# Issuing the last expert gathers of a PEER layer with a shorter queue

**Profiler page.** The page is one execution under the profiler, slowest core; times in us unless marked ns, Lnnn a source line. Parts: engine busy times, 40 slices in busy tenths (PEclk is TensorE's granted clock), DMA queues, the critical chain, the costliest instruction groups (busy, mean ns, idle before and its releaser), DMA issues.

```text
span 393.0 us, 3081 instructions; the slowest of 8 cores (390.2 to 393.0 us)
## 1 busy us (share of the span) xinstructions
PE 246.5 (63%) x969; PEld 95.9 (24%) x969; DVE 217.3 (55%) x438; ACT 105.9 (27%) x292; POOL 86.0 (22%) x92
## 2 busy tenths in 40 slices
PE   0528689999752973984427566574662555666963
PEld 0528585435210222442002001010100110000110
DVE  2779728878483213170398666973349733343352
ACT  1342203122300022232207222072220622222324
POOL 4024020000000000025114443136321253322500
PEclk9956688899985897799555855657555585555698
DMA  7999999999999999999999999999999999999991
GB/s 196 316 333 319 302 358 318 339 335 343 341 339 339 336 342 333 343 329 341 334 340 337 330 330 343 324 346 328 338 337 337 333 333 329 325 334 334 332 301 57
DMA packets 18133, 126.76 MB, mean 323 GB/s; under 512 B 2035, under 2 KB 2307, under 8 KB 3523
## 3 DMA queue, kind: packets, MB, share of 16 engines
q0 software_dynamic: 9648, 67.11, 50.7%
q1 hardware_dynamic: 8290, 59.30, 45.3%
q10 hardware_dynamic: 180, 0.16, 0.1%
HBM read 126.31 MB, written 0.26 MB: 322 GB/s over the span
## 4 chain that ended last, share of the span: by engine, by line
DMA 52%; PE 23%; DVE 13%; ACT 5%; issue 3%; POOL 2%; SPq 2%; POOLq 0%; DVEq 0%
DMA raw<-in_expert_uv,eidx 29%; PE bank L874 20%; DMA ring<-in_wstream 18%; DMA raw<-in_expert_uv,last_idx 5%; DVE mod L603 3%; DVE raw L851 2%; PE bank L924 2%; SPq L341 1%; POOL raw L407 1%; ACT wd L561 1%; POOL raw L417 1%; ACT L553 1%; ACT L539 1%; ACT wg L557 1%; DVE cand L819 1%
## 5 line engine op out<-in xcount | busy, mean ns | idle before, releaser
L874 PE MATMUL bank<-raw,wd 128*64 128x512 f32 x256 | 107.7, 953 | 87.1 <-ACT wd L561 84.3
L851 DVE SCALAR_TENSOR_TENSOR raw<-raw,xn2d 128x1024 f32<-128x1024 f32 x64 | 77.9, 1224 | 93.0 <-DMA raw<-in_expert_uv,eidx 89.8
L407 POOL DMA_INDIRECT raw<-in_expert_uv,eidx x61 | 65.4, 1072 | 236.9 <-DVE eidx L826 118.7
L603 DVE SCALAR_TENSOR_TENSOR mod<-ring,csm,mod 128x512 f32<-128x512 f32 (+1 forms) x64 | 66.0, 1031 | 10.8 <-DMA ring<-in_wstream 5.3
L874 PEld LDWEIGHTS bank<-raw,wd 128*64 128x64 f32 x256 | 19.2, 191 | 173.5 <-ACT wd L561 160.3
L553 ACT ACTIVATE gel<-actv 128x1 f32<-128x1 f32 x64 | 12.9, 201 | 136.3 <-DVE raw L851 136.3
L874 PE MATMUL bank<-ring,xw 128*64 128x512 f32 (+1 forms) x80 | 26.2, 695 | 1.2 <-DMA ring<-in_wstream 1.2
L561 ACT ACTIVATE wd<-keep,wg 128x64 f32<-128x64 f32 x64 | 22.2, 347 | 2.1
L557 ACT ACTIVATE wg<-gate,gel 128x1 f32<-128x1 f32 x64 | 18.8, 294 | 2.1
L874 PE MATMUL bank<-ring,xn2T 128*64 128x256 f32 x128 | 17.2, 430 | 0.7 <-ACT xn2T L521 0.7
L924 PE MATMUL bank<-latw,xa 128*128 128x160 f32 x64 | 13.4, 377 | 5.8 <-ACT xa L450 5.8
(11 more groups left out here) (192 smaller groups left out, 264.6 us busy)
## 6 DMA issues: line engine op xcount, KB each, us to landing
ring<-in_wstream SPq DMA_DIRECT2D x50, 1024.0 KB, 18.9
latw<-in_lat_w SPq DMA_DIRECT2D x2, 832.0 KB, 26.5
tab<-in_tab SPq DMA_DIRECT2D x1, 1571.5 KB, 37.2
xa<-in_xa SPq DMA_DIRECT2D x1, 1536.0 KB, 21.1
key_sb<-in_keys SPq DMA_DIRECT2D x1, 1024.0 KB, 24.9
raw<-in_expert_uv,eidx POOLq DMA_INDIRECT x61, 20.5
xa<-in_xa SPq DMA_DIRECT2D x1, 512.0 KB, 10.2
wkT<-in_k_upT SPq DMA_DIRECT2D x1, 256.0 KB, 34.5
```

The lines of the kernel that those rows point to most:

```text
L407: nc.gpsimd.indirect_dma_start(raw[:, n % NB].rearrange("p a d -> p (a d)"), None, expert_uv, index).then_inc(s_got[n % NB], 16)
L603: last = v.scalar_tensor_tensor(m, rows_in, csm[:, 2, k:k + 1], m, ALU.mult, ALU.add)
L851: v.scalar_tensor_tensor(raw[:, n % NB, 0, :], raw[:, n % NB, 0, :], 1.0, xn2d[:].rearrange("p e n -> p (e n)"), ALU.mult, ALU.mult, accum ...
L874: return nc.tensor.matmul(o, l, r, start=bool(first), stop=bool(last))
```

**Old kernel.**

| | us |
|---|---|
| time, median of 3 runs (lowest to highest) | 390.46 (389.28 to 391.18) |
| span of the profiled execution, slowest core | 393.0 |
| spans of the 8 cores in it | 390.2 to 393.0 |
| busy in it: PE, DVE, ACT, POOL | 246.5, 217.3, 105.9, 86.0 |
| bytes moved, mean rate | 126.76 MB, 323 GB/s |

**Task.**

```python
D_MODEL, SEQ, PEER_HEADS, PEER_KEYS, PEER_TOPK = 1024, 512, 8, 128, 16
def peer(xn, w_query, sub_keys1, sub_keys2, expert_u, expert_v):
    ...
    eidx = (jnp.take_along_axis(i1, ci // PEER_TOPK, axis=-1) * PEER_KEYS
            + jnp.take_along_axis(i2, ci % PEER_TOPK, axis=-1))
    gate = jax.nn.softmax(sc.astype(jnp.float32), axis=-1).astype(xn.dtype)
    ...
        act = jnp.einsum('cd,chkd->chk', xc, expert_u[ec])
        w = gc * jax.nn.gelu(act)
        return jnp.einsum('chk,chkd->cd', w, expert_v[ec])
    ...
def reference(...):
    ...
        y2 = peer(xn2, w_query[l], sub_keys1[l], sub_keys2[l], expert_u[l], expert_v[l])
        h = h + gate2 * rmsnorm(y2, g_post2[l])
```

**Change tried.** Three constants are added. The last fourteen whole tiles (n from 47 to 60) are issued once tile n - 4 is multiplied, not n - 8. The last four whole tiles (57 to 60) wait for the dot product of tile n - 3 as well. Of the six halves, a first one (u) waits until tile n - 4 is multiplied, and each pair in the order of issue also waits for a dot product: that of tile 58, of tile 59 and of tile 60. The buffers, the order of the gathers and all arithmetic stay.

```diff
--- before.py
+++ after.py
@@ -78,6 +78,9 @@
 FULL = SLOTS - TAIL
 TAIL_ORDER = ((0, 0), (1, 0), (0, 1), (2, 0), (1, 1), (2, 1))
 BUSY = 6
+CLOSE = 14
+AHEAD = 4
+LOCK = 4
 
 
 
@@ -402,17 +405,21 @@
                     pool.wait_ge(s_eidx, p + 1)
                 if n >= NB:
 
-                    pool.wait_ge(s_y, n - NB + 1)
+                    pool.wait_ge(s_y, n - (AHEAD if n >= FULL - CLOSE else NB) + 1)
+                if n >= FULL - LOCK:
+
+                    pool.wait_ge(s_dot, n - 2)
                 index = bass.IndirectOffsetOnAxis(ap=eidx[:, p, k:k + 1], axis=0)
                 nc.gpsimd.indirect_dma_start(raw[:, n % NB].rearrange("p a d -> p (a d)"), None, expert_uv, index
                                              ).then_inc(s_got[n % NB], 16)
 
             pool.wait_ge(s_eidx, RPAIRS + 1)
             half_rows = expert_uv.rearrange("e (i d) -> (e i) d", i=2)
-            for t, i in TAIL_ORDER:
+            for j, (t, i) in enumerate(TAIL_ORDER):
                 n = FULL + t
+                pool.wait_ge(s_dot, FULL + j // 2 - 2)
                 if i == 0:
-                    pool.wait_ge(s_y, n - NB + 1)
+                    pool.wait_ge(s_y, n - AHEAD + 1)
                 index = bass.IndirectOffsetOnAxis(ap=last_idx[:, i, t:t + 1], axis=0)
                 nc.gpsimd.indirect_dma_start(raw[:, n % NB, i, :], None, half_rows, index).then_inc(s_last[t][i], 16)
```

**Outcome.** Change in run time: +1.3%.

| | before | with the change |
|---|---|---|
| median of the runs, us | 390.18 | 394.87 |
| lowest to highest, us | 389.28 to 391.18 | 394.57 to 394.96 |
| ratio, 95% interval | | 1.0126 [1.0112, 1.0141] |

What follows compares the result with a forecast made beforehand. The prediction took the kernel to be bound by its gathers, priced the shorter queue at nothing and counted 0.8 us won at the ragged end, with the work after the last landing unchanged: 389.7 us, within 387.3 to 391.8.

Steps and rivals of the forecast that it cites:

- 3.9 us of queued work: At each gather issued four tiles ahead, 3.9 us of work stays queued, so the slowest DMA engine should not run dry.
- bound by its gathers there: Where the change acts, the kernel waits for its gathers: DMA share 1.00 at 326 GB/s from 320 to 340 us.
- the other side: Fourteen gathers issued with 3.9 us in hand let engines idle, 0.15 us each: about 392.5 us; chance of slower 0.16.
- 0.8 us of the ragged end: At 380 to 386 us, where the DMA share falls to 0.54, 0.8 of 2.2 us lacking was taken to come back.
- engines which share something: If DMA engines share bandwidth, holding leading ones back lets late ones catch up sooner; if each is limited alone, nothing returns.
- the 6.1 us after the last landing: Work from the last landing at 386.88 us to the end of the span at 393.0, 6.1 us, was taken to stay.

**Why the prediction was wrong.**

The forecast was 389.7 us within 387.3 to 391.8; the kernel took 394.87 us. The step that failed is the one that held 3.9 us of queued work to be enough: the sum priced the waits at nothing and counted 0.8 us as won. The main cause of the loss is that the gathers of the last fourteen whole tiles are issued only four tiles ahead: gather n once tile n - 4 is multiplied, not n - 8. With all the waits of the whole tiles and the halves as before the kernel took 1.13% more (0.93 to 1.33), with four ahead for the whole tiles and no other wait 0.86% (0.53 to 1.18), with the whole change 1.26%; with six ahead it took as long as before (ratio 0.9998, 0.9981 to 1.0015). With four ahead, the end of an issue came 2.7 us before the first DMA engine was through with the tile before (the mean of tiles 48 to 56); six ahead it was 6.0 us. The last three tiles come in halves, u and v apart; the waits of these six cost 0.76% (0.55 to 0.97) when they stand alone.

Point by point:

- **That the kernel is bound by its gathers there: right.** The DMA share was 1.00 at 326 GB/s before, and the loss shows between the landings: from tile 46 to the last landing 56.7 us passed with the change and 53.0 before, in the mean of the cores.
- **That 3.9 us of queued work are in hand at each issue, and that this costs nothing: the number was right, the conclusion was wrong.** The last engine had 4.0 us in hand (the mean of tiles 48 to 56). But a gather is spread over 16 engines, and a landing shows only the last of them. At tile 57 the first engine was 5.2 us ahead of it in the trace of before (the mean of the cores); in the six other traces, ahead of the waits, at tiles 40 and 46, it was 3.6 to 4.5 us. When the queue was shortened, that lead was idled away: between the landings of tiles 38 and 50 the mean engine was idle 1.3 us with the change (1.1 and 1.6 us in the other two kernels with four ahead), against 0.4 before and 0.3 with six ahead. With a single such pause at tile 47 and the deep queue afterwards the kernel took 0.31% more (0.12 to 0.50%), about 1.2 us. In the change the engines were within 1.1 us of each other at tile 57, but none had more than about 4 us of work.
- **The packets take longer in the short queue, and the forecast had no such term.** With four ahead an 8 KB packet took 399 to 401 ns in the mean, with eight or six ahead 382 to 388: 3.4 to 5.0% of the 32 us between tiles 50 and 60, 1.1 to 1.6 us. The engines did not run dry meanwhile: between the landings of tiles 50 and 57, some 22 us, the mean engine was idle 0.2 us with the change (0.1 and 0.4 us in the other two kernels with four ahead) and 0.3 us before. That it is the short queue and not the level engines was shown by the single pause: level engines with a deep queue, 386 ns. How a short queue lengthens packets is not shown.
- **The time that a gather takes to begin was left out, but 2.7 us in hand cover it.** With the waits of the halves alone the queue had run dry at the first half. Its first packet started 0.7 to 1.0 us after the end of the issue, and the first engine's arrival came 2.6 to 3.2 us after it; eight packets of 159 ns are 1.3 us of that, so 1.3 to 1.9 us are left. The Trainium skill (page "DMA: Bandwidth & Descriptors", section "Anatomy of one DMA — SWDGE (gpsimd) path") gives about 2.0 us of fixed time for a DMA on this path, most of it at completion; the trace has less, and about half of it lies before the first packet.
- **That the other side would cost 0.15 us a gather: right in kind, too small in size.** It gave 392.5 us, 2.1 us over before. Four ahead for the whole tiles alone cost 3.4 us, and the whole change 4.9 us.
- **The halves weren't priced at all.** The forecast dealt with them as with whole tiles. A half is 0.5 MB and lasts about 1.55 us, but its issue takes 0.94 us or more and 0.3 us more pass between two, and the third u half waits for a product behind which the last two v halves stand in GpSimd's order. The end of an issue came 1.4 to 2.5 us before the first engine was through with the piece before. In the trace of the change GpSimd issued the last three halves at 374.80, 376.40 and 377.64 us, and the last landed at 386.05. Giving the halves their old waits back, with all others kept, brought the stretch from tile 60 to the last landing from 10.95 down to 9.94 us; adding the halves' waits alone raised it to 11.86 us.
- **That 0.8 us of the ragged end would come back: wrong.** With the engines brought level by the one pause, the idle time of the mean engine between tile 60 and the last landing was 1.7 us, against 2.5 with six ahead, and yet that stretch took 9.8 us against 9.5. The ragged end was never a loss in full: in the last 3 us before the last landing a 4 KB packet took 159 ns in the trace of before, 201 ahead of that, so the late engines were already sped up by the others' silence. That fits engines which share something, as the forecast supposed, and then an idle engine costs less than its share; what they share, within the core or with another, no run shows.
- **That the 6.1 us after the last landing stay: not in the profile.** On the slowest core they took 6.1 us before and 7.1 with the change. The rows stand below the list. The four products right behind the landing took 1.09 us before, at a granted clock of 1.00 (2.4 GHz), and 1.99 with the change, at 0.50 (1.2 GHz); in the 6 us up to 386 us TensorE had been busy 3.43 us before and 2.03 with the change. The mean of the cores went from 6.4 to 7.1 us, but with six ahead it was 7.1 us as well, in a kernel that took no longer; so no run shows that this is part of the loss.
- **The slowest of eight cores is the metric.** With the change the longest span of a run stood 2.1 us above the mean of the eight (the mean of four runs), in sixteen runs of the kernel before 1.5 us. That is about 0.6 us of the loss, on another chip; it may come from the short queue, but no run shows that.

The end of the slowest core, two rows of before and then two of the change:

```profile
387.02 1.09 PE bank L874 x4
386.00:393.00 7.00, 2.32 (x10) 0.53 (x6) 1.71 (x4) 2.97 (x7) 0.00 (x0) 0.82 0.12 39
386.19 1.99 PE bank L881 x4
386.00:393.00 7.00, 2.56 (x6) 0.82 (x6) 1.73 (x4) 0.95 (x3) 0.00 (x0) 0.50 0.11 37
```

The first and the third are start, length, engine and count; the others are length, busy time and count of PE, PEld, DVE, ACT and POOL, clock, DMA share and GB/s.

What stays open: the parts don't add up. All waits of the whole tiles cost 1.13% and the waits of the halves alone 0.76%, 1.89% in sum, but both together 1.26%. A reading that fits is that both pay once for letting the queue down, but this was only argued. Nor is it shown why the packets take longer in a queue of four, whether waiting for descriptors or for memory, since the trace doesn't name the engine of a packet. Five ahead was not run, so the limit lies somewhere between 2.7 and 6.0 us in hand at the first engine.

**What to carry to other kernels.**

The landing of a gather is that of its last DMA engine; the first was 4 to 5 us ahead here, so the work in hand has to be reckoned from that one. Work in hand that outlasts the start of the next gather isn't enough by itself: with 2.7 us in hand at the first engine the mean engine was idle 0.2 us in 22, and the packets still took 3 to 5% longer. Four tiles of 3.1 us were too few here, six were enough; no run shows where between them the limit lies. A ragged end of the DMA share is no reserve that pacing brought back here. A DMA share near 1.00 doesn't prove that the queue is deep enough: look at the GB/s beside it, 329 four ahead against 343 six ahead.

**What the runs showed of the hardware.**

- The 16 engines of a core kept a steady distance between first and last arrival in the kernel before: 5.0 to 5.2 us at tiles 40, 46, 52, 57 and 60, in the mean of the cores (4.1 to 4.3 us at the first four of them where only the halves wait). One pause of the queue cut it from 3.6 us at tile 46 to 1.9 at tile 57. The arrivals of tile 57 lie spread over those 5 us, with no one or two stragglers.
- The typical packet is the same with any queue: the median is 309 ns for 8 KB and 159 ns for 4 KB in every trace. What changes is the tail. In the change 5% of the 8 KB packets between tiles 48 and 57 took over 771 ns, with six ahead over 698 ns.
- A gather of half tiles that found the queue dry had its first packet 0.7 to 1.0 us after the end of its issue; in all traces the last landing came 0.3 to 0.7 us after the end of the last packet.
